# Second half of v four steps behind the first instead of seven, its weights ahead of x tile 6, and the gate's bias addition ahead of the output norm

**Trace summary.** One profiled execution on the slowest core, in us unless ns is written; L12 is line 12 of the kernel. 1 busy time (PEld: TensorE's weight loads), 2 busy tenths in 40 slices (PEclk: granted clock), 3 DMA queues, 4 the chain that ended last, 5 costly groups with the idle time before them and its releaser, 6 DMA issues.

```text
span 716.3 us, 10241 instructions; the slowest of 8 cores (710.2 to 716.3 us)
## 1 busy us (share of the span) xinstructions
PE 692.8 (97%) x3846; PEld 328.0 (46%) x3846; DVE 468.5 (65%) x614; ACT 341.2 (48%) x520; POOL 96.7 (13%) x164
## 2 busy tenths in 40 slices
PE   7869999999999999999999999999999999999987
PEld 3434444444444544444444444444444444444433
DVE  2849776698898989889983412403314167887875
ACT  3848444857768685776864012021121124444331
POOL 2539540010101001010111000100010000000000
PEclk9989999999999999999999999999999999999998
DMA  8963144321303032130336411221132575756633
GB/s 180 290 173 66 25 68 66 59 32 28 60 0 59 1 60 29 31 60 0 59 51 146 87 30 30 49 40 30 30 49 40 106 183 134 209 147 178 186 106 111
DMA packets 38842, 58.98 MB, mean 82 GB/s; under 512 B 20165, under 2 KB 20805, under 8 KB 38410
## 3 DMA queue, kind: packets, MB, share of 16 engines
q0 software_dynamic: 12240, 25.20, 21.9%
q1 hardware_dynamic: 26400, 33.05, 15.4%
q10 hardware_dynamic: 154, 0.07, 0.1%
HBM read 69.47 MB, written 9.72 MB: 111 GB/s over the span
## 4 chain that ended last, share of the span: by engine, by line
PE 90%; DVE 4%; DMA 4%; issue 1%; ACT 1%; POOL 0%; DVEq 0%; POOLq 0%; ACTq 0%; SPq 0%
PE psA L454 62%; PE psA L671 8%; PE psA L629 8%; PE psA L441 4%; DMA ring<-wst 3%; PE psA L462 2%; PE psA L483 2%; PE psA L693 2%; DVE ylru L944 1%; PE psA L473 1%; DVE zy L973 1%; DMA ylru<-xin 1%; PE psA L427 0%; ACT S L724 0%; DVE ylru L1216 0%
## 5 line engine op out<-in xcount | busy, mean ns | idle before, releaser
L454 PE MATMUL psA<-hT,ring 128*128 128x512 bf16 x1536 | 338.1, 379 | 0.0
L454 PEld LDWEIGHTS psA<-hT,ring 128*128 128x128 bf16 x1536 | 148.4, 98 | 174.7 <-issue 0.4
L1264 POOL DMA_DIRECT2D ring<-wst x80 | 43.6, 554 | 394.7 <-PE psA L494 213.8
L1134 DVE SCALAR_TENSOR_TENSOR S<-S,psA 128x1024 f32<-128x1024 f32 x16 | 19.4, 1220 | 110.1 <-PE psA L454 110.1
L1049 DVE SCALAR_TENSOR_TENSOR mg<-mg,pv 128x1024 f32<-128x1024 f32 x48 | 61.6, 1284 | 20.4 <-ACT mg L771 19.5
L848 ACT ACTIVATE S<-psA,hb 128x1024 f32<-128x1024 f32 x16 | 17.8, 1115 | 118.3 <-PE psA L454 116.9
L441 PE MATMUL psA<-ring,hT 128*128 128x512 bf16 (+1 forms) x272 | 61.6, 387 | 9.1 <-DMA ring<-wst 5.7
L1268 POOL TENSOR_TENSOR smalls<-smalls,nhalf 128x1 f32<-128x1 f32 (+1 forms) x67 | 47.3, 712 | 168.3 <-DVE smalls L1180 121.5
L671 PE MATMUL psA<-hT,zy 128*128 128x512 bf16 x256 | 59.6, 386 | 0.0
L629 PE MATMUL psA<-ring,mg 128*128 128x512 bf16 x256 | 57.7, 379 | 0.1
L454 PE MATMUL psA<-zy,ring 128*128 128x512 bf16 x256 | 56.6, 379 | 0.0
(11 more groups left out here) (152 smaller groups left out, 813.1 us busy)
## 6 DMA issues: line engine op xcount, KB each, us to landing
ring<-wst POOLq DMA_DIRECT2D x80, 256.0 KB, 5.6
hT<-xin SPq DMA_DIRECT2D x16, 512.0 KB, 4.5
yout<-ylru SPq DMA_DIRECT2D x16, 512.0 KB, 3.2
ylru<-xin SPq DMA_DIRECT2D x10, 512.0 KB, 9.3
mg<-xin SPq DMA_DIRECT2D x6, 512.0 KB, 10.5
hT<-wpg POOLq DMA_DIRECT2D x2, 1024.0 KB, 16.2
S<-pin POOLq DMA_DIRECT2D x1, 1056.0 KB, 10.6
wab<-wabx POOLq DMA_DIRECT2D x1, 512.0 KB, 5.2
```

Source lines behind the costliest of these rows:

```text
L454: m = mm(psA[:, BANKS[key][h], :], lhsT=ring[:, i % NRING, k, :], rhs=src[:, k, c0:c0 + 512], start=(k == 0), stop=(k == KC - 1))
L1134: stt(out=ta(v), in0=ta(v), scalar=1.0, in1=pair(("bA", v)), op0=ALU.add, op1=ALU.mult)._wait_ge(pe_bA, v + 1).then_inc(dve_t1, 1)
L1264: ge.dma_start(out=ring[:, i % NRING].rearrange("p k n -> p (k n)"), in_=wst[i]).then_inc(d_o if i >= O0 else d_r[i % NRING], 16)
```

**Timings so far.**

- time, median of 3 runs: 718.06 us (717.5 to 718.11)
- profiled execution: its time, its span: 717.4 us, 716.3 us (slowest core; the others from 710.2)
- TensorE busy (matmul): 692.8 us, 97% of the span
- VectorE, ScalarE, GpSimd busy: 468.5, 341.2, 96.7 us
- chain that ended last: PE, DVE, DMA, issue, ACT: 90%, 4%, 4%, 1%, 1%
- DMA engines' share, 20 to 30 us, 80 to 90 us: 1.00, 0.00

**Task.**

```
h = RMSNorm_pre(x);  u, v, g_sg, x_lru, g_lru = split(h @ w_in)
z = RMSNorm(v by 4 heads of 256)
s = causal chunk mix of z (chunks of 128) + b;  y_sg = u * s * silu(g_sg)
xc = conv4(x_lru);  y_lru = RG-LRU(xc) * silu(g_lru)
merged = sig_a(h) * (y_sg @ Wa) + sig_b(h) * (y_lru @ Wb)
x += RMSNorm_post(merged @ w_out)
x += sigmoid(x @ w_ple_gate + b) * (p @ w_ple)
```

**Patch.** LAG goes from 7 to 4, so that half 1 of tile 0 is at step 5, not 8, and there are 22 steps in place of 25. GpSimd issues chunks 4 to 7 two by two in its steps 1 and 2, in place of one by one in steps 3 to 6; x tiles 6 to 9 each wait until one of these chunks has landed. VectorE copies the transposes of tile 1 in its step 0, ahead of the mean square of x tile 2. The small loads, the masks and the set-up copies go later. In the output stage `gate_bias(t)` stands ahead of the norm of tile t+3.

```diff
-LAG = 7
+LAG = 4
@@ tensor_engine
-                if j == 6:
+                if j == 5:
                     te.wait_ge(act_nrm, NROW)
@@ vector_engine, first stage
             for j in range(NSTEP + 2):
-                if j < NT and j % 2:
+                if 1 < j < NT and j % 2:
                     copy_hT(j)
                 if j < NT + 2:
                     of_step(j - 1, 1, ms_v)
                 if j + 1 < NT:
                     norm_x(j + 1)
+                if j == 0:
+                    copy_hT(1)
                 if j + 2 < NT:
                     ms_x(j + 2)
...
-                if j == 11:
+                if j == 13:
                     setup()
-                if j == 13:
+                if j == 17:
                     split_rows()
-                if j == 14:
+                if j == 18:
                     setup_rows()
@@ vector_engine, output stage
             for t in range(NT):
+                if t < NB:
+                    gate_bias(t)
                 if t + 3 < NT:
                     ms_o(t + 3)
                     out_norm(t + 3)
-                if t < NB:
-                    gate_bias(t)
-                if t + 3 < NT:
                     residual(t + 3)
@@ gpsimd_engine
             for j in range(NSTEP + 1):
-                if 3 <= j < 7:
-                    refill(1 + j)
+                if 1 <= j < 3:
+                    refill(2 + 2 * j)
+                    refill(3 + 2 * j)
...
-                if j == 9:
+                if j == 11:
                     masks()
@@ sync_engine
             def load_x(t):
                 if t >= NX:
                     sp.wait_ge(dve_xn, t - NX + 1)
+                if 6 <= t < 10:
+                    sp.wait_ge(d_r[t - 2], 16)
...
             for t in range(5, NT):
                 load_x(t)
-                if t == 10:
-                    sp.dma_start(out=sgw_f, in_=sgw.rearrange("p (h t) -> p h t", h=4)).then_inc(d_small, 16)
-                    sp.dma_start(out=sgws_f, in_=sgws.rearrange("p (h t) -> p h t", h=2)).then_inc(d_small, 16)
-                    sp.dma_start(out=sconvT, in_=sconv).then_inc(d_small, 16)
-                    sp.dma_start(out=h0T[:].rearrange("p c q -> p (c q)"), in_=slru).then_inc(d_small, 16)
+            sp.dma_start(out=sgw_f, in_=sgw.rearrange("p (h t) -> p h t", h=4)).then_inc(d_small, 16)
+            sp.dma_start(out=sgws_f, in_=sgws.rearrange("p (h t) -> p h t", h=2)).then_inc(d_small, 16)
+            sp.dma_start(out=sconvT, in_=sconv).then_inc(d_small, 16)
+            sp.dma_start(out=h0T[:].rearrange("p c q -> p (c q)"), in_=slru).then_inc(d_small, 16)
```

**Estimate beforehand.** TensorE was taken to bound the kernel, with early gains reaching the end; 6.6 us from the first stage and 3.5 us from the output stage sum to 10.1 us, giving 708 us, range 705 to 712.5.

**After the run.** The edit saved 0.79% of the run time.

The changed kernel takes 712.92 us (median of 4 runs, 712.11 to 713.33) against 718.09 us (median of 4, 717.50 to 720.22). The ratio of the mean times is 0.9921, 95% interval 0.9899 to 0.9944. By the medians that is faster by 5.2 us, half of the forecast 10.1 us, and at the upper end of the forecast range, 705 to 712.5 us (0.4 us above it). Some executions of the experiments show one die at a lower granted clock and take 3% or more longer; times and ratios are of the others alone.

What follows compares the result with a forecast made beforehand.

Steps and rivals of the forecast that it cites:

- the start: First stage: less waiting and low clock, less new waits, so the middle begins near 89 us, not 95.3; gain 6.6 us.
- the end: Output stage: with the bias addition first, the wait and low clock at the gate of tile 14 fall; gain 3.5 us.
- the new waits at the start: First stage: about 2 us lost to waits for x tile 6 and for VectorE and GpSimd in steps with two halves.
- The wait for the chunks: First stage: TensorE's wait for chunks 4 to 7, 5.42 us from 38.8 us on, goes away; 5.4 us gained.
- low clock behind it: First stage, behind the chunk wait: eight slowed matmuls cost about 1.8 us, the transposes that follow some 0.4; both gained.
- The copy of tile 1: First stage: a 2.8 us wait goes, most returns as a wait for x tiles 2 to 5; about 1 us gained.
- The pace after x tile 6: First stage: each step with two halves keeps TensorE busy about 4 us; a 512 KB x tile arrives faster.
- strongest slower case: First stage: x tiles 6 to 9 arrive late, some 4 us lost at each step; about 723 us; chance of slower 0.05.
- the output of tile 13: Output stage: with the norm of tile 16 about 1.2 us later, this output may hold TensorE for a moment.

**Why the prediction was half right.**

The measured gain, 718.09 to 712.92 us, ratio 0.9921 (0.9899 to 0.9944), has two parts of like size. With the bias addition alone moved the kernel was faster by 0.36% (0.22 to 0.50%), some 2.6 us; with the start alone changed by 0.40% (0.27 to 0.53%), some 2.9 us. Forecast were 3.5 us for the end and 6.6 us for the start. The waits that the forecast named did fall. The term that failed is that of the new waits at the start: about 2 us were allowed, and one wait of 3.3 to 5.9 us by core came, with a lower clock behind it. A path by which it came, ScalarE's program order, was not in the forecast at all.

**The wait for the chunks.** The forecast took away 5.4 us of waiting for chunks 4 to 7 and about 2.2 us of low clock behind it. Both went. But against the "about 2 us of new waits", for x tile 6 and the other engines together, TensorE now idled 3.3 to 5.9 us by core, 5.15 on the slowest, until ScalarE could copy the transposes of tile 4. The sixteen matmuls behind that wait took 5.2 to 6.4 us by core and not 3.62, another 1.6 to 2.8 us. The main cause is that the change only exchanges which of two loads is late: the wait for the chunks had been 3.5 to 5.4 us by core, the one in its place is 3.3 to 5.9. x tile 6 now goes behind the chunks, is issued at 25.7 us on the slowest core, needs 7.4 us to land, and is squared at 33.1 us. The DMA engines are busy throughout (share 0.96 to 1.08 from 24 to 40 us).

Two runs show the exchange. With the hold of x tiles 6 to 9 taken out of the changed kernel, x tile 6 was squared at 25.4 to 28.5 us by core in place of 31.0 to 33.1, but TensorE waited 5.8 to 8.8 us for the chunks, and the kernel was faster than the one before by only 0.50% (0.31 to 0.69%). With half of the bytes of chunks 4 to 7 left out, x tile 6 was squared at 27.9 to 30.8 us, the middle stage began 3.0 us sooner on the median core, and the kernel was faster than the one before by 1.22% (0.84 to 1.60%), where the change gave 0.79%. Even so x tile 6 took 5.9 us to land in place of 7.1 at the median, so crowding is only a part of the time; what the rest is stays open.

The Trainium skill, "DMA: Bandwidth & Descriptors", section "Issuing engines are not separate DMA queues", says that transfers started by different engines run on the same 16 DMA engines and interleave. The trace agrees: x tile 6, issued by SyncE, landed 1.2 us quicker when the chunks that GpSimd had issued beside it carried half of the bytes.

**ScalarE's program order.** The forecast did not see that x tile 6 is waited for two steps before it is needed. ScalarE squares tile j+2 ahead of copying the transposes of tile j, so at step 4 the copy that half 0 of tile 4 needs stood 4.6 us behind a load that it does not use, and half 1 of tile 0 stood behind half 0 of tile 4 on TensorE. With that one copy put ahead, the kernel was faster than the one before by 1.10% (0.95 to 1.26%) in place of 0.79%, and the middle stage began at 89.5 us on the median core in place of 92.1. x tile 6 landed no sooner, so this gain is the order's.

The Trainium skill, "PSUM — Partial Sum Buffer", section "Engine vs sequencer instructions", calls ScalarE's queue "strict FIFO". The trace agrees: 4.63 us of idling in front of the square, and the copy right behind it.

**The copy of tile 1.** The forecast kept about 1 us of the 2.8 us that this wait had cost. The wait went fully, but on the slowest core TensorE then waited 1.34 and 1.54 us for x tiles 2 and 3, and eight matmuls behind these waits took 3.55 us in place of 1.89: 4.5 us against 2.8, a small loss there. No run moves this copy alone, so this is read from the two traces only. On the slowest core of each, waits and low clock between 15 us and the middle stage sum to 14 us both times (the idle times in the timeline's brackets, and what groups took beyond their time at the full clock): 11.8 of waits and 2.2 of clock before, 9.3 and 4.5 after. The waits shrank, and nearly all of that went into the clock. These sums do not hold all of it: on these two cores the middle stage begins at 95.3 and 94.1 us.

**The pace after x tile 6.** The forecast held that each step with two halves lasts about 4 us and that x tiles come faster than that. As a pace this was right: from 41.6 to 81.2 us the steps took 3.9 to 4.4 us, with one wait of 0.3 us. As the time of one tile it was not: x tile 6 took 6.0 to 7.4 us by core from issue to landing, and ScalarE already stood in front of it. The forecast's strongest slower case, a wait at each of the tiles 6 to 9, did not come about; only tile 6 was waited for.

**The end.** The forecast was up to 4.7 us and 3.5 us in the sum; the measured 2.6 us (1.6 to 3.6) does not contradict it. The wait ahead of the gate of tile 14 fell from 3.15 to 0.98 us, since the addition itself is still waited for, and a new wait of 0.51 us came in behind the output of tile 13, as forecast. The stretch from the fold to the last gate fell from 15.5 us on five cores and 17.2 on three to 14.1 on all. The forecast was read off a core on which the clock had also fallen; on five of the eight cores of that profile the same 3.15 us wait had left it at its upper level, and there only 1.4 us were to be had. That share is not fixed: in the profile of the kernel with the start alone changed, the same wait brought the clock down on all eight cores (16.8 to 17.2 us).

**What to carry to other kernels.**

Where the DMA engines were saturated here, putting one load ahead of another moved the wait to the other; add up the bytes ahead of each consumer, at the landing times that the trace shows beside such traffic, before booking the gain. Then look what stands behind each wait in the program of every engine that waits in order: a prefetching step two tiles ahead can hold up work that is ready now. And read a wait's price on all cores, because the clock behind it may have fallen on some and not on others.

**What was not expected of the hardware.**

The granted clock fell after short gaps that a sum of waits does not show. The windows of TensorE on the slowest core after (window, length, busy and matmuls, granted clock, DMA share, GB/s):

```profile
20.00:24.00 4.00, 1.11 (x17) 0.99 0.88 208
24.00:28.00 4.00, 4.00 (x20) 0.58 1.04 126
28.00:32.00 4.00, 2.18 (x17) 1.00 1.08 241
32.00:36.00 4.00, 0.67 (x2) 0.77 0.96 295
36.00:40.00 4.00, 4.00 (x11) 0.50 0.99 328
```

TensorE was busy for 1.11 us of the four from 20 us on, and ran the next four mostly at the lower of its two levels, 1.2 GHz of 2.4. From 36 to 40 us, after 5.15 us of idling, all of it ran there. So each of the two rounds of waiting was paid again in clock, 1.7 and 2.8 us, which is why the waits' fall from 11.8 to 9.3 us brought so little on this core.
